# Two transformer blocks on one core: modulation units moved from mixer 2 to FFN 1, and the norm of kk on fewer columns

### What does this kernel compute?

```python
c_act = jax.nn.silu(c)
mod = (c_act @ w_ada[l] + b_ada[l])[:, None, :]          # 2048 x 12288 weights, once per block
sh1, sc1, g1, sh2, sc2, g2 = jnp.split(mod, 6, axis=-1)
h = rms_norm(x, norm_mix[l]) * (1.0 + sc1) + sh1
x = x + g1 * hybrid_mixer(h, ...)                        # retention, RWKV-7, MoBA
h = rms_norm(x, norm_ffn[l]) * (1.0 + sc2) + sh2
x = x + g2 * conv_glu_ffn(h, w_ffn_up[l], ffn_conv_w[l], ffn_conv_b[l], w_ffn_down[l])
...
# inside the RWKV-7 mixer, 8 heads of 64:
kk = (k * k_k).reshape(B, S, H, N)
kk = kk / jnp.maximum(jnp.sqrt(jnp.sum(kk * kk, axis=-1, keepdims=True)), 1e-12)
bonus = (jnp.sum(rh * kh * r_k, axis=-1, keepdims=True) * vh).reshape(B, S, C)
```

### Which lines change?

Three parts. First, mixer 2 makes no modulation units (it made nine); in FFN 1 up nine of the eleven turns make three units each instead of two, and there VectorE makes one low part in eight (slab 5 of each eight) instead of one in two, GpSimd the other seven. Units are cut into quarters of four products, and TensorE's sums are placed at slab 7 of the first half, slab 4 of the second and at the end. Second, the squared norms of kk are summed into 32 partitions for each of the four tiles (256 columns in all instead of 1024), go through maximum, square root and reciprocal in that form, and TensorE spreads the result back with eight one-hot products. Third, the orders around it: VectorE makes the bonus and kh before it multiplies kk, and in mixer 2 ScalarE copies the gate weights later.

```diff
-SPOTS2 = (12, 16, 20, 24, 32, 40, 48, 56, 64)
-MIX_UNITS2 = (72, 72 + len(SPOTS2))
+UP_UNITS1 = ((1, 2), (9, 3), (1, 2))
+UNITS2 = MIX_UNITS1[1] + 7 + sum(a * b for a, b in UP_UNITS1) + 10
...
+LOWS = ((B1_UP, B1_DOWN, 8), (B1_DOWN, B2, 2), (B2_UP, N_SLABS, 2))
+LOW_AT = {8: 5, 2: 1}
... TensorE, RWKV
-            for b in range(2):
-                ins = mm(bank[4 + b], blk64, halves(11)[:, b, :], True, True)
-                if b:
+            for j in range(4):
+                ins = mm(bank[6][32 * j:32 * j + 32, 0:S], blk64[:, 0:P:4], tiles(11)[:, j, :], True, True)
+                if j == 3:
                     ins.then_inc(sem.kk_sum, 1)
...
-            group(G_TQK, 7, 8)
+            group(G_TQK, 7, 8, (0,))
+            pe.wait_ge(sem.bonus_ready, 1)
+            pe.wait_ge(sem.kk_ms, 2)
+            for j in range(4):
+                for h in range(2):
+                    r = 32 * j + 16 * h
+                    ins = mm(pair(2)[rows(h), j, :], ident[:, r:r + 1].broadcast_to([P, 64]), page(11)[:, 0:S], j % 2 == 0, True)
+                if j == 3:
+                    ins.then_inc(sem.kk_sum, 1)
+            group(G_TQK, 7, 8, (1,))
... ScalarE
-            fn(page(11), page(11), ACT.Sqrt).then_inc(sem.kk_sd, 1)
+            fn(page(11)[:, 0:S], page(11)[:, 0:S], ACT.Sqrt).then_inc(sem.kk_sd, 1)
... VectorE
-            V.reciprocal(page(11), page(11)).then_inc(*at.up(sem.step))
-            dve.wait_ge(*at.last)
-            tt(page(10), page(10), page(11), ALU.mult).then_inc(*at.up(sem.step))
+            V.reciprocal(page(11)[:, 0:S], page(11)[:, 0:S]).then_inc(*at.up(sem.kk_ms))
+            dve.wait_ge(sem.bonus_sum, 1)
+            tt(page(3), flat(2), page(2), ALU.mult).then_inc(*at.up(sem.bonus_ready))
+            tt(page(1), page(1), page(9), ALU.mult).then_inc(*at.up(sem.kh_ready))
+            dve.wait_ge(sem.kk_sum, 2)
+            tt(page(10), page(10), flat(2), ALU.mult).then_inc(*at.up(sem.kk_ms))
... loads of FFN 1 up: {slab of the turn: half of the unit}
-            groups(B1_UP, NFF, {3: 0, 6: 1, GS + 3: 0, GS + 6: 1}, 2 * GS)
+            at = B1_UP
+            for turns, units in UP_UNITS1:
+                groups(at, turns, {3: 0, 6: 1, GS + 3: 0, GS + 6: 1} if units == 2 else
+                       {1: 0, 3: 1, GS: 0, GS + 2: 1, GS + 4: 0, GS + 7: 1}, 2 * GS)
+                at += 2 * GS * turns
... TensorE, FFN up
+                            if units == 3 and k == (7, 4)[half]:
+                                finish(0, units * per, 0 if i is None else i)
...
-                        if units == 2:
+                        if units == 2 or units == 3 and half == 1:
                             finish(0, units * per, 0 if i is None else i)
... VectorE, FFN up
+                            if units == 3:
+                                quarters = [(0, q) for q in range(4)] + [(1, 0), (1, 1)] if half == 0 else \
+                                    [(1, 2), (1, 3)] + [(2, q) for q in range(4)]
...
-            ffn(B1_UP, 0, [(1, 2, 45), (3, 2, 46), (NFF - 5, 2, 46), (1, 2, 46)])
+            ffn(B1_UP, 0, [(1, 2, 45), (2, 3, 62), (7, 3, 62), (1, 2, 46)])
```

More of the change, by code:

```diff
@@ L128, in by_pe @@
 def by_pe(u):
-    return u < LOOP_UNITS[0] or LOOP_UNITS[1] <= u < MIX_UNITS1[1] or MIX_UNITS2[0] <= u < MIX_UNITS2[1]
+    return u < LOOP_UNITS[0] or LOOP_UNITS[1] <= u < MIX_UNITS1[1]
 def ada_places(n0, units, spots):
@@ L145 @@
 DOWN_LAST = (0, 1, 4, 5, 2, 3, 6, 7)
+LOWS = ((B1_UP, B1_DOWN, 8), (B1_DOWN, B2, 2), (B2_UP, N_SLABS, 2))
+LOW_AT = {8: 5, 2: 1}
 def lo_signal(n):
-    dve = sum((min(n + 1, n1) - n0) // 2 for n0, n1 in ((B1_UP, B2), (B2_UP, N_SLABS)) if n >= n0)
-    if n % 2 and (B1_UP <= n < B2 or n >= B2_UP):
+    dve = sum((min(n + 1, n1) - n0 + by - 1 - LOW_AT[by]) // by for n0, n1, by in LOWS if n >= n0)
+    if any(n0 <= n < n1 and (n - n0) % by == LOW_AT[by] for n0, n1, by in LOWS):
         return True, dve
@@ L157, in lo_per @@
 def lo_per(n, per):
+    if B1_UP <= n < B1_DOWN:
+        return per // 8 if lo_signal(n)[0] else per * 7 // 8
     return per if n < B1_UP or B2 <= n < B2_UP else per // 2
@@ L608, in pe_mix1 @@
                 for b in range(2):
+                    if turned == 1:
+                        pe.wait_ge(sem.kk_ms, 3)
                     if turned >= 3:
@@ L886, in act_mix1 @@
                     act.wait_ge(sem.kh_ready, 1)
+                    act.wait_ge(sem.bt_ready, 1)
                 copy(halves(7 + n // 2)[:, n % 2, :], bank[(6, 4, 5)[n % 3]]).then_inc(sem.turned_out, 1)
@@ L1018, in dve_mix1 @@
             dve.wait_ge(sem.kk_sum, 1)
-            ts(page(11), flat(2), 1e-24, None, ALU.max).then_inc(*at.up(sem.kk_ms))
+            ts(page(11)[:, 0:S], bank[6][:, 0:S], 1e-24, None, ALU.max).then_inc(*at.up(sem.kk_ms))
             dve.wait_ge(sem.decays, 3)
@@ L1024, in dve_mix1 @@
             dve.wait_ge(sem.kk_sd, 1)
-            V.reciprocal(page(11), page(11)).then_inc(*at.up(sem.step))
-            dve.wait_ge(*at.last)
-            tt(page(10), page(10), page(11), ALU.mult).then_inc(*at.up(sem.step))
+            V.reciprocal(page(11)[:, 0:S], page(11)[:, 0:S]).then_inc(*at.up(sem.kk_ms))
[4 more added lines that the diff above has]
+            tt(page(10), page(10), flat(2), ALU.mult).then_inc(*at.up(sem.kk_ms))
             dve.wait_ge(*at.last)
             tt(page(4), page(10), page(4), ALU.mult).then_inc(*at.up(sem.kt_ready))
-            dve.wait_ge(sem.bonus_sum, 1)
-            tt(page(3), flat(2), page(2), ALU.mult).then_inc(*at.up(sem.bonus_ready))
             tt(page(5), page(5), page(10), ALU.mult).then_inc(*at.up(sem.step))
@@ L1034, in dve_mix1 @@
             tt(page(5), page(5), page(9), ALU.mult).then_inc(*at.up(sem.bt_ready))
-            tt(page(1), page(1), page(9), ALU.mult).then_inc(*at.up(sem.kh_ready))
             def masked(o, src, mask):
@@ L1225, in build, with pe_mix2 @@
         mask_f, mask_b = page(20)[:, S:2 * S], page(20)[:, 0:S]
-        def pe_mix2(pe, st, mm, product, part, spot):
+        def pe_mix2(pe, st, mm, product, part):
             def slot(g, s):
@@ L1234, in slot @@
                 st["slabs"] = GS * g + 2 * s + 2
-                if st["slabs"] in SPOTS2:
-                    spot()
             halves_done = [3 * 2 * GS]
@@ L1420, in act_mix2 @@
             ahead(0, 0)
+            for s in range(1, 4):
+                ahead(0, s)
             act.wait_ge(sem.tables2_landed, 48)
@@ L1423, in act_mix2 @@
             copy(gate_columns(0), wg_in4).then_inc(sem.wg_hi, 1)
-            for s in range(1, 4):
-                ahead(0, s)
             kept("q")
@@ L1483, in act_mix2, with dve_mix2 @@
                 mixed_hi(k)
-        def dve_mix2(dve, at, st, tt, ts, stt, unit_rows, scaled):
+        def dve_mix2(dve, at, st, tt, ts, stt, scaled):
             V = nc.vector
@@ L1498, in dve_mix2 @@
             tt(gate_columns(1), wg_in4, gate_columns(0).bitcast(F32), ALU.subtract).then_inc(*at.up(sem.wg_ready))
-            unit_rows()
             one, zero = page(21)[BOTH, 512:768], page(21)[FWD, 768:1024]
@@ L1744, in _ @@
             sp.dma_start(small[:], wg_in).then_inc(sem.tables2_landed, 16)
-            mixer(B2 + RING, B2_OUT, B2, MIX_UNITS2, SPOTS2)
-            out_slabs(B2_OUT, B2_UP, out_places(B2_OUT, MIX_UNITS2[1]))
+            mixer(B2 + RING, B2_OUT, B2, (0, 0), ())
+            out_slabs(B2_OUT, B2_UP, out_places(B2_OUT, UNITS2))
             groups(B2_UP, 8, {2: 0, 5: 1}, 2 * GS)
@@ L1758, in _, with stretch @@
         def _(pool):
[L1760 to L1768, removed]
+            def stretch(n0, n1, turn, others):
+                with pool.Fori(0, (n1 - n0) // turn) as i:
+                    for k in range(turn):
+                        if k not in others:
+                            q = k % RING
+                            pool.wait_ge(sem.hi_ready, n0 + k + 1 + turn * i)
+                            nc.gpsimd.tensor_tensor(wlo[:, q, :], raw[:, q, :], whi[:, q, :].bitcast(F32),
+                                                         ALU.subtract).then_inc(sem.lo_ready, 1)
+            stretch(0, B1_UP, RING, ())
+            stretch(B1_UP, B1_DOWN, 8, (5,))
+            stretch(B1_DOWN, B2, RING, (1, 3))
+            stretch(B2, B2_UP, RING, ())
+            stretch(B2_UP, N_SLABS, RING, (1, 3))
         @block.scalar
@@ L2159, in up @@
                         done, turns = 1, turns - 1
+                    if turns == 0:
+                        continue
                     before = st["finished"]
@@ L2272, in _ @@
             output(B1_OUT, MIX1, 1, 0, (sem.mix_split, 0, 2))
-            up(B1_UP, 0, 8, [(NFF, 2)])
+            up(B1_UP, 0, 8, UP_UNITS1)
             down(B1_DOWN, 0, 2, 4, True)
             st["free"] = {0: (sem.x_ready, 8), 1: (sem.x_ready, 8)}
-            st.update(unit=MIX_UNITS2[0], units=MIX_UNITS2, spots=SPOTS2, slabs=0, after_taken={MIX_UNITS2[0]: 10})
-            pe_mix2(pe, st, mm, product, part, spot)
```

(56 more changed lines are left out.)

### Where does the old version spend its time?

The page is one execution under the profiler, slowest core; times in us unless marked ns, Lnnn a source line. Parts: engine busy times, 40 slices in busy tenths (PEclk is TensorE's granted clock), DMA queues, the critical chain, the costliest instruction groups (busy, mean ns, idle before and its releaser), DMA issues.

```text
span 2532.5 us, 50098 instructions
## 1 busy us (share of the span) xinstructions
PE 2482.1 (98%) x19604; PEld 2272.7 (90%) x19604; DVE 1442.8 (57%) x2436; ACT 1124.5 (44%) x1324; POOL 1230.9 (49%) x500
## 2 busy tenths in 40 slices
PE   6999999999999999999999999999999999999997
PEld 5897998899999999998888877899999999998886
DVE  3537666266767767776665543265766756443433
ACT  2253334434444444444444444444544444444443
POOL 2674445675444444444443666465444444444442
PEclk9999999999999999999999999999999999999998
DMA  9974565596787777777776465386666575556553
GB/s 397 395 276 160 204 226 216 211 392 225 275 288 265 264 275 281 266 251 279 273 266 249 170 264 207 134 314 251 219 233 221 216 260 185 184 171 202 192 191 116
DMA packets 140381, 611.66 MB, mean 242 GB/s; under 512 B 15584, under 2 KB 15968, under 8 KB 115680
## 3 DMA queue, kind: packets, MB, share of 16 engines
q1 hardware_dynamic: 140256, 609.88, 66.2%
HBM read 607.72 MB, written 2.10 MB: 241 GB/s over the span
## 4 chain that ended last, share of the span: by engine, by line
issue 44%; PE 33%; POOL 20%; DMA 1%; DVE 1%; POOLq 1%; ACT 0%; DVEq 0%; SPq 0%; ACTq 0%
PE psum L1955 32%; POOL wlo L1764 20%; DMA raw<-wstream 1%; POOLq L1761 0%; DMA ada_raw<-adastream 0%; DVE xT L2298 0%; POOLq L1763 0%; DVE gslo L2290 0%; PE psum L2188 0%; DVE arena L2298 0%; ACT arena L1778 0%; DVE psum L2298 0%; ACT whi L1775 0%; ACT gshi L1775 0%; DVE wlo L2290 0%
## 5 line engine op out<-in xcount | busy, mean ns | idle before, releaser
L1764 POOL TENSOR_TENSOR wlo<-raw,whi 128x1024 fp32r<-128x1024 f32 x496 | 1230.7, 2487 | 1272.3 <-ACT whi L1775 1271.6
L1775 ACT ACTIVATE whi<-raw 128x1024 fp32r<-128x1024 f32 x760 | 800.6, 1059 | 949.8 <-PE psum L1955 732.5
L1955 PE MATMUL psum<-hi_h,whi 128*128 128x256 f32 x4224 | 1207.5, 286 | 10.0 <-DVE lo_h L2290 3.0
L1955 PE MATMUL psum<-lo_h,whi 128*128 128x256 f32 x4224 | 1191.1, 282 | 0.0
L1955 PE MATMUL psum<-hi_h,wlo 128*128 128x256 f32 x4224 | 1191.0, 282 | 0.0
L1955 PEld LDWEIGHTS psum<-hi_h,whi 128*128 128x128 f32 x4224 | 798.8, 189 | 23.8 <-issue 7.0
L1955 PEld LDWEIGHTS psum<-hi_h,wlo 128*128 128x128 f32 x4224 | 799.1, 189 | 1.9 <-issue 1.7
L1955 PEld LDWEIGHTS psum<-lo_h,whi 128*128 128x128 f32 x4224 | 798.8, 189 | 0.0
L2290 DVE TENSOR_TENSOR wlo<-raw,whi 128x1024 fp32r<-128x1024 f32 x264 | 377.8, 1435 | 274.6 <-ACT whi L1775 274.6
L2298 DVE SCALAR_TENSOR_TENSOR psum<-ada_raw,cact,psum 128x256 f32<-128x256 f32 x814 | 342.2, 482 | 16.6 <-DMA ada_raw<-adastream 13.2
L1955 PE MATMUL psum<-whi,gshi 128*128 128x512 f32 x704 | 276.3, 393 | 0.3 <-DVE wlo L2290 0.3
(11 more groups left out here) (166 smaller groups left out, 1615.5 us busy)
## 6 DMA issues: line engine op xcount, KB each, us to landing
raw<-wstream SPq DMA_DIRECT2D x760, 512.0 KB, 4.6
ada_raw<-adastream SPq DMA_DIRECT2D x168, 1024.0 KB, 6.5
arena<-adastream SPq DMA_DIRECT2D x24, 1024.0 KB, 17.7
xT<-x_in SPq DMA_DIRECT2D x8, 512.0 KB, 7.4
y_out<-xT SPq DMA_DIRECT2D x4, 512.0 KB, 2.6
gs_pages<-tabs_in SPq DMA_DIRECT2D x2, 512.0 KB, 4.4
gs_pages<-rw_in SPq DMA_DIRECT2D x2, 512.0 KB, 7.1
tabs<-tabs_in SPq DMA_DIRECT2D x1, 482.0 KB, 8.7
```

What stands on the lines that cost most here:

```text
L1764: nc.gpsimd.tensor_tensor(wlo[:, q, :], raw[:, q, :], whi[:, q, :].bitcast(F32), ALU.subtract).then_inc(sem.lo_ready, 1)
L1775: return nc.scalar.activation(out_, in_, ACT.Copy, scale=scale)
L1955: return nc.tensor.matmul(o, lhsT, rhs, start=start, stop=stop, skip_group_check=True)
```

### How long did it take before?

| what | value |
|---|---|
| median of 3 runs | 2538.09 us (2537.25 to 2538.36) |
| the profiled execution | 2534.34 us, span 2532.5 us |
| TensorE matmul busy | 2482.1 us, 98% |
| VectorE busy | 1442.8 us, 57% |
| ScalarE busy | 1124.5 us, 44% |
| GpSimd busy | 1230.9 us, 49% |
| 800 to 1000 us, in the up stage of FFN 1 | TensorE 200.0, VectorE 146.3, GpSimd 90.4 us busy; 267 GB/s |
| 1442 to 1672 us, mixer 2 | TensorE 229.5 of 230 us busy; 207 GB/s |
| first 200 us | TensorE 178.6 us busy; 340 GB/s |
| mean granted clock of TensorE | 0.995 of full speed |

### What did the forecast say?

TensorE, busy 98% of the span, was taken to set the time. Sum: 2538 - 17 (mixer 2) + 1 (gaps) + 4 (FFN 1 up) - 2.5 (norm of kk) = about 2523 us; predicted 2522 us, range 2511 to 2534.

### What happened to the run time?

Change in run time: +1.7%.

The changed kernel takes 2577.48 us (median of 6 runs, 2574.06 to 2589.49) against 2537.44 us for the kernel before beside it (6 runs): 1.0166 times as long, 95% interval 1.0145 to 1.0186. It is 40 us slower, where 16 us faster was forecast and the range ended at 2534 us.

What follows compares the result with a forecast made beforehand.

Steps and rivals of the forecast that it cites:

- 17 us off for mixer 2: Mixer 2: nine modulation units' products leave TensorE, 17.2 us at 1.9 us each, nearly all counted as gained.
- 2.5 us off for the norm of kk: Norm of kk: shorter reciprocal (6.5 to about 1.75 us), most of a 4.2 us wait gone, eight broadcasts more; net 2.5 us.
- 1 us lost for gaps that the units had filled: Mixer 2: about 1 us of the gain lost to gaps that the removed units had filled.
- 4 us lost in FFN 1 up for units finished slightly late: FFN 1 up: tight order of units and TensorE's sums, charged 0.3 to 0.5 us a turn, 4 us in all.
- the forecast's own estimate: FFN 1 up: VectorE has units ready within some 0.3 us of TensorE's request at slabs 7 and 4 of the halves.
- The strongest way to the other side: FFN 1 up: units 1.5 to 2 us late, late loads holding slabs; 18 us or more back, 2542 us; slower 0.04.
- Capacity: FFN 1 up: VectorE's work even, GpSimd 36.5 us of a 46.4 us turn, traffic some 310 GB/s; it fits.

### Why was the prediction wrong: one term left out the order of a queue?

The forecast was 2522 us, from four terms: 17 us off for mixer 2, 2.5 us off for the norm of kk, 1 us lost for gaps that the units had filled, and 4 us lost in FFN 1 up for units finished slightly late. (They add up to 2523.5 us.) The kernel took 2577 us. The term that failed is the one for FFN 1 up: 4 us were charged, and the stretch that holds it grew by 67.5 us.

**The main cause.** Loads of unit weights wait for VectorE to give their buffer back, in the same in-order queue that issues the weight slabs, and the change put them ahead of slabs that VectorE's progress cannot reach in time. The queue stood 250 us in FFN 1 up in front of such loads (40 us before), ScalarE then waited 266 us for slabs (none before), and TensorE waited 47 us in all for low parts, units and lo_h. With the same loads moved two or three slabs later, the last of them into the next turn, and nothing else changed, the kernel took 2527.1 us instead of 2577.5: 50 us from places in a queue. With the loads in their places but sent to a buffer that nobody waits for, it took 2529.2 us (one run, and VectorE then reads other weights). The Trainium skill says under "DMA: Bandwidth & Descriptors", section "Anatomy of one DMA — SWDGE (gpsimd) path", that DMA engines do not wait on semaphores and that any such wait happens on the issuing sequencer before dispatch; the trace agrees, with the load of a second half issued about 0.2 us after the merge that frees its buffer, and the slabs behind it (these loads go out from the sync engine's queue).

**The step that failed.** I checked VectorE's time, GpSimd's time, the bytes and the place of TensorE's sums, each against a turn of 46.4 us, and never wrote down when each load may be issued. The rows would have given it. A turn's third unit can hand its first half back only after the taps of the first half of the turn and after TensorE's sum of the unit before; the load of its second half stood ahead of slab 15, but could go only once the second unit was merged. By the forecast's own estimate that was just when TensorE reached slab 4 of the second half, 12 slabs of 2.9 us, or some 35 us, into the turn. The queue wants to reach slab 15 about 26 us in (nine slabs), because in the kernel before it runs some six slabs ahead of TensorE. It was held 8 us there in the turn shown, and its lead is about that: from 700 us on in the kernel before, ScalarE took a slab 7.6 us after its issue on average, and landing took 4.6 us of that (median). It also feeds itself: late slabs make late taps, behind which VectorE makes the next pieces (VectorE waited 135 us for ScalarE's taps, 68 us before), so the delay returned in turn after turn, and a turn went from 46.4 us to 52.4 us, in the one that I measured from one copy of the tap weights to the next.

**The strongest way to the other side was named but far too small.** It held just this queue ("late loads of the third unit hold up the weight slabs"), but gave it 18 us or more, 2542 us, and the chance of a slower kernel was put at 4%: it was something that follows if units finish late, not something that the order of the queue forces in every turn. The stretch with FFN 1 up grew by 67.5 us: 45 us of new waits (48.1 less 3.3 in the whole of it), about 4.8 us for the nine sums that moved there, and the rest, about 18 us, in the same matmuls. The granted clock explains some 12 us of these, by an estimate from slices of 20 us: it was 0.84 in the slice behind the wait of 6.1 us, 0.91 in five others, and 1.00 or 0.99 in the rest; before it was 1.00. Some 5 us more are likely the overlap that every wait breaks: a matmul takes 282 ns but the next ends 118 ns behind it, and there were some 30 more waits (an estimate; no run shows it by itself). That a wait on TensorE costs more than its length was not in my sum, nor were the moved sums, which cost about as much in FFN 1 up as mixer 2 gained by losing them.

**A second cause, not foreseen: 9 us where FFN 1 up begins.** Before, VectorE made every odd low part and GpSimd paused between its own. After, GpSimd makes five in a row there, just while VectorE splits the activations: that split took 1386 ns an operation instead of 700 ns and the copy of tap weights behind it 2365 ns instead of 169, the first unit came 6.1 us late for TensorE, which then ran 20 us at a mean clock of 0.85. With every odd low part given back to VectorE in the first turn alone, on top of the later loads, the operation took 747 ns, the copy 168 ns, the wait was 1.4 us and the kernel took 2518.4 us instead of 2527.1. The slowed operations of the split read two operands in SBUF (the activation and its high part); the copy reads only one, so two operands are not the only way to be held up. Multiply-adds with one operand in PSUM did not slow. Later in the stage this shows side by side: with the later loads, while GpSimd made two low parts from 834.6 to 839.4 us, four multiply-adds with an operand in PSUM took 1.66 us together, as they do elsewhere, and VectorE's own low part behind them, with two operands in SBUF, took 2.09 us instead of 1.21. The Trainium skill states this rule under "SBUF — State Buffer", section "Who interferes with whom": a VectorE instruction with two SBUF inputs contends with a GpSimd instruction that reads SBUF. The section calls the shared ports an exclusive lock, and by that rule an operation can wait for the end of a whole low part; the trace agrees, with lo_h between 472 and 2620 ns and a low part at about 2400 ns. I had counted operations per turn and not what stood beside them at the entry. No run varied the operands alone, so the mechanism rests on these durations; that the sequence of low parts is the cause was tried.

**What was right.** Capacity: with the later loads TensorE was busy for all of the 400 us from 700 to 1100 at 312 GB/s (about 310 forecast), with GpSimd busy 73% and VectorE 71%; three units a turn fit. The run with two units a turn and GpSimd's larger share, where nine units are not made at all, took 2521.7 us and shows the share free of cost from the second turn on; in the first it is the second cause above. Mixer 2: 17.7 us shorter, against 17.2 us forecast for the products alone. Another 4.4 us for sums left it as well, and a new wait of 2.7 us for xT appeared, probably one that the units had filled. In all four experiments the clock fell behind that wait (0.74 over 20 us with the later loads, at most 0.88 in the others), and mixer 2 came out 12 to 14 us shorter only; in the changed kernel it stayed at 1.00. Norm of kk: 4.0 us gained up to the end of mixer 1 where 2.5 were forecast, and 2.4 to 3.8 in the experiments, which all have that change; the reciprocal took 1742 ns instead of 6540, and TensorE's wait of 4.2 us ahead of the transposes is gone.

With both faults taken out the kernel takes 2518.4 us, 4 us under the forecast. That it is so near is in part luck. In its trace mixer 2 is 12.6 us shorter and not 16, FFN 1 up costs 2.2 us and not 4, the start gains 2.7 us, and 2.8 us come off in stretches that the forecast left alone; the kernel before beside it also took 2 us less than the 2538 that the sum starts from. The large terms were good to a few us each, and what was missing was the order of the loads.

### What carries over to other kernels?

When work moves between stages, check more than busy time and bytes. For each load in a shared in-order queue, write down when its buffer comes free and when the queue would reach it; if the first is later, everything behind that load waits, and a ring's lead is soon gone. When an engine waits for data, follow the wait up step by step, past the engine that is named: here TensorE named GpSimd, GpSimd ScalarE, ScalarE a load, the load its queue, and the queue VectorE. And where a steady turn is fine, look at its entry on its own.

### What did the runs show of the hardware that was not expected?

- Short waits of TensorE cost more than they last. Behind a wait of 6.1 us the mean granted clock was 0.84 to 0.85 over 20 us, a mix of 2.4 and 1.2 GHz that costs about 3 us more (an estimate: 15% of 20 us). Behind the wait of 2.7 us in mixer 2 it was 0.74 over 20 us in one run and 1.00 in another of nearly the same kernel, so that the cost of such a gap is not fixed.
- A VectorE operation of 128x256 with two SBUF operands took 472 ns alone and up to 2620 ns beside GpSimd's low parts of about 2400 ns, while multiply-adds with one operand in PSUM had a mean of 484 ns from 640 to 1100 us, with GpSimd busy 73% of the time. A copy of 128x32 from SBUF to SBUF took 169 ns alone and 2365 ns behind the last of five low parts in a row, ending with it.
- 1 MB loads landed in 7.5 us (median) at 311 GB/s and in 6.6 us at 271 GB/s, and 0.5 MB slabs in 5.5 instead of 4.6 us; from 700 to 1100 us neither cost TensorE anything, which was busy throughout with a ring of four slabs.
